# A two-branch encoder layer on eight cores: samples' states loaded as bf16 ahead of time and updated with channels on partitions, instead of being turned by TensorE

**Trace summary.** One profiled execution on the slowest core, in us unless ns is written; L12 is line 12 of the kernel. 1 busy time (PEld: TensorE's weight loads), 2 busy tenths in 40 slices (PEclk: granted clock), 3 DMA queues, 4 the chain that ended last, 5 costly groups with the idle time before them and its releaser, 6 DMA issues.

```text
span 1250.7 us, 23787 instructions; the slowest of 8 cores (1238.6 to 1250.7 us)
## 1 busy us (share of the span) xinstructions
PE 1143.8 (91%) x7112; PEld 587.0 (47%) x7112; DVE 871.5 (70%) x1359; ACT 729.8 (58%) x1280; POOL 445.9 (36%) x348
## 2 busy tenths in 40 slices
PE   4868999999999999999979799999999999999865
PEld 3433444444444444444456354555555555555543
DVE  2554886978788787868765487666677766677643
ACT  5344656455473746445545447777777777777532
POOL 4312322313242323224434434444444444444342
PEclk9978999999999999999989699999999999999988
DMA  8999454545455362514463957566756565466232
GB/s 243 166 172 178 131 160 130 135 156 128 153 132 172 97 194 75 145 64 115 136 153 109 275 149 193 146 182 153 177 144 183 163 154 170 143 172 168 81 119 85
DMA packets 210875, 187.70 MB, mean 150 GB/s; under 512 B 83225, under 2 KB 185197, under 8 KB 208574
## 3 DMA queue, kind: packets, MB, share of 16 engines
q1 hardware_dynamic: 193806, 170.44, 47.3%
q0 software_dynamic: 16944, 15.73, 8.5%
HBM read 112.44 MB, written 69.36 MB: 145 GB/s over the span
## 4 chain that ended last, share of the span: by engine, by line
PE 66%; DVE 9%; issue 8%; ACT 8%; DMA 6%; SPq 1%; POOL 1%; DVEq 0%; ACTq 0%; POOLq 0%
PE R L656 16%; PE MO L1541 9%; PE MO L1550 9%; PE R L1450 7%; DVE acc L967 5%; PE R L627 4%; PE R L628 4%; PE R L1471 3%; DMA Wx<-w_in 2%; PE R L1502 2%; PE R L1512 2%; DMA XF<-xp 2%; ACT raw L794 2%; PE R L1483 1%; PE R L1559 1%
## 5 line engine op out<-in xcount | busy, mean ns | idle before, releaser
L967 DVE SCALAR_TENSOR_TENSOR acc<-raw,cst,acc 128x512 f32<-128x512 bf16 (+1 forms) x324 | 277.4, 861 | 71.3 <-ACT raw L794 31.4
L656 PE MATMUL R<-xT,Wx 128*128 128x512 bf16 (+1 forms) x864 | 194.2, 373 | 9.2 <-ACT raw L794 7.6
L1099 POOL TENSOR_TENSOR aTr<-mx,ug 128x512 bf16<-128x512 f32 (+1 forms) x72 | 86.8, 1206 | 317.8 <-DVE mx L1007 317.7
L1852 POOL TENSOR_TENSOR XR<-XR,nf_bc 128x1024 f32<-128x1024 f32 x34 | 80.0, 2354 | 286.6 <-ACT XR L1663 286.6
L656 PE MATMUL R<-xT,Wg 128*128 128x512 bf16 (+1 forms) x576 | 133.3, 376 | 8.8 <-DVE ug L1000 7.1
L656 PE MATMUL R<-xT,Wu 128*128 128x512 bf16 (+1 forms) x576 | 130.3, 369 | 10.2 <-DVE ug L1000 10.2
L1541 PE MATMUL MO<-Wo,aT 128*128 128x512 bf16 x544 | 129.9, 382 | 0.1
L656 PEld LDWEIGHTS R<-xT,Wx 128*128 128x128 bf16 x864 | 81.1, 99 | 95.3 <-issue 18.9
L1550 PE MATMUL MO<-Wo,bT 128*128 128x512 bf16 x544 | 125.1, 383 | 0.6 <-DVE XR L1745 0.6
L786 ACT ACTIVATE acc<-R,cst 128x512 f32<-128x512 f32 (+1 forms) x108 | 81.2, 752 | 75.5 <-PE R L656 72.1
L767 ACT COPY VS<-R 128x1024 f32<-128x1024 f32 x34 | 34.2, 1013 | 142.2 <-PE R L628 142.2
(11 more groups left out here) (250 smaller groups left out, 2008.5 us busy)
## 6 DMA issues: line engine op xcount, KB each, us to landing
XF<-xp SPq DMA_DIRECT2D x32, 512.0 KB, 4.9
XR<-xp SPq DMA_DIRECT2D x32, 512.0 KB, 4.0
yp<-XR SPq DMA_DIRECT2D x32, 512.0 KB, 2.7
actd<-actb SPq DMA_DIRECT2D x96, 128.0 KB, 1.9
aT<-atd SPq DMA_DIRECT2D x17, 512.0 KB, 4.9
xtd<-xT SPq DMA_DIRECT2D x8, 1024.0 KB, 7.4
atd<-aTr SPq DMA_DIRECT2D x64, 128.0 KB, 3.7
xT<-xtd SPq DMA_DIRECT2D x8, 1024.0 KB, 6.3
```

Of the source, the lines that this page charges most:

```text
L656: ins = nc.tensor.matmul(P[:, 0:T], lhsT=W[:, kk, c * 128:(c + 1) * 128], rhs=X[:, kk, 0:T], start=(kk == 0), stop=(kk == 7))
L967: ins = nc.vector.scalar_tensor_tensor(out=A, in0=src, scalar=cwb[:, p, k:k + 1], in1=A, op0=ALU.mult, op1=ALU.add)
L1099: aT_ready.inc(nc.gpsimd.tensor_tensor(out=aTr[h % 4][:, 0:T], in0=mx[:, h % 2, 0:T], in1=ug[h % 2][:, 0:T], op=ALU.mult))
L1852: fin_ready.inc(nc.gpsimd.tensor_tensor(out=XR[(t - 2) % 3][:], in0=XR[(t - 2) % 3][:], in1=nf_bc[:], op=ALU.mult))
```

**Old kernel.**

- median of 3 runs: 1256.85 us (1256.17 to 1343.83)
- the profiled execution: 1251.73 us, span of its slowest core 1250.7 us
- TensorE matmul, busy: 1143.8 us (91%)
- VectorE / ScalarE / GpSimd, busy: 871.5 (70%) / 729.8 (58%) / 445.9 us (36%)
- 1147 to 1161 us, one tile of the steady second phase: TensorE / VectorE / ScalarE / GpSimd busy: 13.73 / 11.37 / 10.57 / 6.86 us of 14.00; granted clock 1.00
- 1133 to 1147 us, TensorE busy: 13.73 us of 14.00
- 1190 to 1200 us, granted clock of TensorE: 0.66 (1.00 from 1170 to 1190 us)
- transposing loads of the second phase, 1,280 rows of 256 bf16 each: 17, landing after 8.0 to 8.2 us (median)

**Computes.**

```python
def mixer_layer(x, conv_state, h0, ...):
    h = rms_norm(x, norm_in_w) @ w_in
    u, v, g, z, xbc, dt_raw = jnp.split(h, SPLITS, axis=-1)
    a_out, vn = gmlp_branch(u, v, g, ...)
    b_out, h_last, new_conv = mamba_branch(z, xbc, dt_raw, conv_state, h0, ...)
    y = x + jnp.concatenate([a_out, b_out], axis=-1) @ w_out
    return y, vn, h_last, new_conv

def ssd_scan(x, dt, a, bm, cm, h0, chunk):      # chunk = 64
    ...
    xdt = x * dt[..., None]
    cb = jnp.einsum('bclgn,bcsgn->bclsg', cm, bm)
    y_diag = jnp.einsum('bclsg,bclsge,bcsgep->bclgep', cb, l_dec, xdt)
    states = jnp.einsum('bclgn,bclge,bclgep->bcgepn', bm, decay_to_end, xdt)
    chunk_decay = jnp.exp(a_cum[:, :, -1])
    def step(h, inp):
        s, d = inp
        return h * d[..., None, None] + s, h
    h_last, h_in = lax.scan(step, h_init, (states over chunks, chunk_decay over chunks))
    y_off = jnp.einsum('bclgn,bcgepn,bclge->bclgep', cm, h_in, jnp.exp(a_cum))
    return y_diag + y_off, h_last
```

**Change tried.** The samples' states exist twice. Two casting stores of GpSimd's queue in the first phase write all four states as bf16 to a new tensor `hsd`; four transposing loads at tiles 17, 19, 21 and 23 bring them as `hSb`, one tile for each sample, for the `yo` matmuls. The f32 states are loaded into `SS` as they lie in memory, channels on partitions, two at tile 28 and two at tile 32. There GpSimd multiplies them by the decays, which `sample_decays` has put into the matching order, and VectorE adds the new part; for that `state_sample` exchanges the two operands of the state matmul, so that eight matmuls of 128 columns give channels on partitions. The result is stored from the same place. Between the state matmuls of the two samples stands the first half of the previous tile's output matmuls. Only the prompt's last state is still turned, by `state_out`; its copy goes to room left by the weights `Wz`. The new semaphores and the buffer names are left out below.

```diff
                         carry(m, 1)
                     if m < 8 and h in (2, 4):
                         scaled(2 * m + (h == 4))
+                    if m == 6 and h in (5, 7):
+                        q = slice(2 * (h == 7), 2 * (h == 7) + 2)
+                        st_hs.inc(nc.gpsimd.dma_start(out=hsd[q], in_=sssm[q]))
                     if 2 <= m < 6 and h in (5, 7):
                         k = 2 * (m - 2) + (h == 7)
                         st_woa.inc(nc.gpsimd.dma_start(out=wod[k], in_=w_out[128 * k:128 * k + 128, :]))
...
         Mt = [sb("Mt%d" % i, (128, 2048), BF16) for i in range(2)]
         CBm = [sb("CBm%d" % i, (128, 2, 128), BF16) for i in range(2)]
         xdd = [sb("xdd%d" % i, (128, D), BF16) for i in range(2)]
-        hTf = [sb("hTf%d" % i, (128, D), F32) for i in range(3)]
-        hTb = [sb("hTb%d" % i, (128, D), BF16) for i in range(2)]
+        hTf = sb("hTf", (128, D), F32)
+        hTb = sb("hTb", (128, D), BF16)
+        hSb = [sb("hSb%d" % i, (128, D), BF16) for i in range(NS)]
+        cdj = sb("cdj", (128, NS, 8), F32)
         ye = [sb("ye%d" % i, (128, 512), F32) for i in range(2)]
         bT = [sb("bT%d" % i, (128, 8, 128), BF16) for i in range(2)]
         XR = [sb("XR%d" % i, (128, D), F32) for i in range(3)]
 
-        SS, SSo = [[xT[b][:].rearrange("p k t -> p (k t)").bitcast(F32)[:, q * 1024:(q + 1) * 1024].rearrange("p (j n) -> p j n", n=128)
-                    for q in range(2)] for b in (1, 0)]
+        xTf = [b[:].rearrange("p k t -> p (k t)").bitcast(F32) for b in xT]
+        SS = [xTf[1 - q // 2][:, q % 2 * 1024:q % 2 * 1024 + 1024].rearrange("p (j n) -> p j n", n=128) for q in range(NS)]
+        SSp = Wz.rearrange("p k n -> p (k n)").bitcast(F32)[:, 0:1024]
         nf_bc = sb("nf_bc", (128, D), F32)
...
         def states(t):
 
             if t < 32:
-                return [(t, 0, 0, slice(0, 128))]
-            return [(32 + 2 * (t - 32) + q, 1 + q, q, slice(64 * q, 64 * q + 64)) for q in range(2)]
-
-
-        H_START = {0: 1, 32: 66, 33: 67, 34: 72, 35: 73}
+                return [(t, slice(0, 128))]
+            return [(32 + 2 * (t - 32) + q, slice(64 * q, 64 * q + 64)) for q in range(2)]
 
         def h_add(n, g):
-            return (2 * n + 2 if n < 32 else {32: 68, 33: 70, 34: 74, 35: 76}[n]) + g
+            return 2 * n + 2 + g
 
         def pe_scan():
             P = [R0[:, 0:512], R0[:, 512:1024]]
...
                 yd_full.inc(ins)
                 read_Y[0] = (b_ready, 2 * t + g + 1)
                 pe.wait_ge(*read_Y[1])
-                for n, _, hb_, tq in states(t):
-                    pe.wait_ge(hTb_ready, 2 * n + g + 1)
+                for n, tq in states(t):
+                    if n < 32:
+                        pe.wait_ge(hTb_ready, 2 * n + g + 1)
+                    else:
+                        pe.wait_ge(ld_hs, 64)
+                    hT = hTb if n < 32 else hSb[n - 32]
                     w = tq.stop - tq.start
                     for q in range(4):
                         k = 4 * g + q
-                        ins = nc.tensor.matmul(R2[:, 512 + q * 128 + tq.start:512 + q * 128 + tq.stop], lhsT=hTb[hb_][:, k * 128:(k + 1) * 128],
+                        ins = nc.tensor.matmul(R2[:, 512 + q * 128 + tq.start:512 + q * 128 + tq.stop], lhsT=hT[:, k * 128:(k + 1) * 128],
                                                rhs=xbc[f % 2][:, 10 + g, 128 * r + tq.start:128 * r + tq.start + w], start=True, stop=True)
                 yo_full.inc(ins)
                 read_Y[1] = (yoe_ready, 2 * t + g + 1)
...
             def state(t):
                 f, r = t // 2, t % 2
                 pe.wait_ge(xdd_ready, t + 1)
-                for n, _, _, tq in states(t):
-                    for g in range(2):
-                        pe.wait_ge(*read_P[g])
-                        st_full.inc(nc.tensor.matmul(P[g], lhsT=xtok[f % 2][tq, r, 1024 + g * 128:1152 + g * 128],
-                                                     rhs=xdd[t % 2][tq, g * 512:(g + 1) * 512], start=True, stop=True))
-                        read_P[g] = (h_done, h_add(n, g))
+                for g in range(2):
+                    pe.wait_ge(*read_P[g])
+                    st_full.inc(nc.tensor.matmul(P[g], lhsT=xtok[f % 2][:, r, 1024 + g * 128:1152 + g * 128],
+                                                 rhs=xdd[t % 2][:, g * 512:(g + 1) * 512], start=True, stop=True))
+                    read_P[g] = (h_done, h_add(t, g))
+
+            def state_sample(t, q):
+
+                f, r = t // 2, t % 2
+                pe.wait_ge(xdd_ready, t + 1)
+                n, tq = states(t)[q]
+                for g in range(2):
+                    pe.wait_ge(*read_P[g])
+                    for j in range(4 * g, 4 * g + 4):
+                        ins = nc.tensor.matmul(P[g][:, j % 4 * 128:j % 4 * 128 + 128], lhsT=xdd[t % 2][tq, j * 128:(j + 1) * 128],
+                                               rhs=xtok[f % 2][tq, r, 1024 + g * 128:1152 + g * 128], start=True, stop=True)
+                    st_full.inc(ins)
+                    read_P[g] = (h_done, h_add(n, g))
 
             def gram(t, b):
                 pe.wait_ge(b_ready, 2 * t + 2)
...
                 b_full.inc(ins)
                 read_O[c] = (xb_ready, 2 * t + c + 1)
 
-            def turn(src, full, reader):
-
+            def state_out():
+
+                pe.wait_ge(h_done, h_add(31, 1))
                 for b in range(2):
                     pe.wait_ge(*read_P[b])
                 for j in range(8):
-                    ins = nc.tensor.matmul(R0[:, j * 128:(j + 1) * 128], lhsT=src(j), rhs=identF[:], start=True, stop=True)
-                full.inc(ins)
-                read_P[0] = read_P[1] = reader
-
-            def state_in(q):
-                pe.wait_ge(ld_ss[q % 2], 16 * (q // 2 + 1))
-                turn(lambda j: SS[q % 2][:, j, :], init_full, (h_done, H_START[32 + q]))
-
-            def state_out(n, buf):
-                pe.wait_ge(h_done, h_add(n, 1))
-                turn(lambda j: hTf[buf][:, j * 128:(j + 1) * 128], fin_full, (ss_ready, n - 31 + 1))
+                    ins = nc.tensor.matmul(R0[:, j * 128:(j + 1) * 128], lhsT=hTf[:, j * 128:(j + 1) * 128], rhs=identF[:], start=True, stop=True)
+                fin_full.inc(ins)
+                read_P[0] = read_P[1] = (ss_ready, 1)
 
             cb(0, 0)
             for zb in range(4):
...
                 if t >= 1:
                     out_a(t - 1, 1)
                     gram(t - 1, 1)
-                if t < 34:
+                if t < 32:
                     state(t)
+                elif t < 34:
+                    state_sample(t, 0)
                 if t >= 1:
                     out_b(t - 1, 0)
+                if 32 <= t < 34:
+                    state_sample(t, 1)
+                if t >= 1:
                     out_b(t - 1, 1)
                 if t == 31:
-                    state_out(31, 0)
-                    state_in(0)
-                    state_in(1)
-                if t == 32:
-                    state_out(32, 1)
-                    state_out(33, 2)
-                    state_in(2)
-                    state_in(3)
-                if t == 33:
-                    state_out(34, 1)
-                    state_out(35, 2)
+                    state_out()
 
         def act_scan():
             def silu_z(m, zb, B):
...
 
             def state_copy(t):
 
-                for n, hf_, hb_, _ in states(t):
-                    for g in range(2):
-                        act.wait_ge(h_done, H_START[n] if n == 0 or n > 31 else h_add(n - 1, g))
-                        if t > 0:
-                            act.wait_ge(yo_full, 2 * (t - 1) + g + 1)
-                        hTb_ready.inc(nc.scalar.copy(out=hTb[hb_][:, g * 512:(g + 1) * 512], in_=hTf[hf_][:, g * 512:(g + 1) * 512]))
+                for g in range(2):
+                    act.wait_ge(h_done, 1 if t == 0 else h_add(t - 1, g))
+                    if t > 0:
+                        act.wait_ge(yo_full, 2 * (t - 1) + g + 1)
+                    hTb_ready.inc(nc.scalar.copy(out=hTb[:, g * 512:(g + 1) * 512], in_=hTf[:, g * 512:(g + 1) * 512]))
 
             def rstd2(t):
                 src, dst, ready = sg2[t % 2], rs2[t % 2], rs2_ready
...
                 if t + 1 < 32:
                     state_copy(t + 1)
                 if t == 31:
-                    ss_copy(31)
-                    state_copy(32)
-                if t == 32:
-                    ss_copy(32)
-                    ss_copy(33)
-                    state_copy(33)
+                    state_turned()
                 if 2 <= t < 32:
                     final(t - 2)
-                if t == 33:
-                    ss_copy(34)
-                    ss_copy(35)
 
         def dve_scan():
             def y_half(t, g):
...
                 diag_ready.inc(nc.vector.tensor_reduce(out=sg2[t % 2], in_=dgj[:], axis=AX.X, op=ALU.add))
 
             def state_add(t):
```

(79 more changed lines are left out.)

**Forecast.** TensorE was taken to bound the second phase until tile 30, then serial turns and PSUM copies the last 80 us. 8.1 + 14.2 + 5.1 + 3.0 + 1 = 31.4 us off 1256.85 gave 1226 us, range 1218 to 1237.

**Effect.** New time over old: 0.9745, so faster.

The kernel after took 1227.0 us (median; 1223.71 to 1258.75), the kernel before in the same comparison 1259.11 us. The ratio is 0.9745, with a 95% interval of 0.9724 to 0.9766: 32 us of 1256.

The account below looks back on a forecast made before the run.

Parts of the forecast that it names:

- First stop: From 1171.55 to the square at 1182.66: one turn and ScalarE's copy stay, about 8.1 us go.
- Second stop: From the turn at 1201.51 to the matmul at 1215.71: goes whole, 14.2 us; tile 33 needs only long-loaded states.
- Third stop: From 1228.73 to 1233.84, near the end of the kernel: goes whole, 5.1 us.
- The order and the clock: Tiles 32 and 33: interleaved output matmuls fill VectorE waits, 1.7 and 1.3 us; faster output matmuls at 1195.96, 1 us.
- The transfers, counted as nothing: Second phase until tile 30: four transposing loads and first-phase casting stores use queues with idle time, so cost nothing.

**Why the prediction was right, and where it was off.**

**The sum.** Forecast was 1226 us (31.4 us less), measured 1227.0, ratio 0.9745. The main cause is what was forecast: TensorE's turns of the samples' states and the PSUM copies chained to them stood one behind the other on the path that sets the end, and the change takes them away. With the four inbound turns put back, and only these, the last stretch of the kernel (from the prompt's turn to the end) grows from 47.0 to 62.2 us; with the four outbound turns put back, to 56.8 us. Those are 15.2 and 9.8 us of the 32.1 us by which the stretch had shrunk. With the new order of the matmuls undone it is 5.5 us longer. That is 30.5 us; 1.3 us are the ScalarE copy that lies on the path only where an outbound turn is followed by an inbound one, and 0.3 us are left unassigned. The total came closer than its terms did: the turns were put some 0.5 us too high and the order with the clock 1.4 us too low.

**First stop: the two inbound turns after the prompt's state, with their copies and a cast, 8.1 us forecast.** From the prompt's turn to the next square of the final norm on ScalarE it is 11.11 us before and 2.79 after: 8.3 us. Right.

**Second stop: two outbound and two inbound turns between tiles 32 and 33, 14.2 us forecast.** The chain lost all of the turns, but 0.9 us of tile 33's matmuls, formerly done while TensorE waited for a copy, now stand on it: from the output matmuls to the first product of tile 33 it is 1.09 us instead of 14.65, so 13.6 us. Nearly right.

**Third stop: two outbound turns after tile 33, 5.1 us forecast.** With all four outbound turns put back, each pair takes 5.05 us of the chain, and the stretch grows by 9.8 us. Right but for 0.3 us.

**The order and the clock, 3.0 and 1 us forecast: too small.** Half of the output matmuls was to fill TensorE's waits for VectorE's adds (1.7 us at tile 32, 1.3 at tile 33), and of the 2.1 us that a low clock cost sixteen output matmuls (5.55 us instead of 3.45) only half was counted. With the samples' state matmuls together again the kernel took 1232.3 us and the last stretch was 5.5 us longer; with the new order alone in the kernel before it was 4.9 us shorter. The waits were sized well: 1.4 us at tile 32 and 1.5 at tile 33 on the slowest core of the first of these two kernels. The rest there, 2.8 us, is the clock: sixteen output matmuls at 5.85 instead of 3.45 us, and 0.4 us in the state matmuls ahead of them. The chains of the kernels before and after say the same: from the square to tile 33 they lose 3.8 us and inside tile 33 another 1.6, so 5.4 us where 4.0 were forecast. The term that was mis-sized is the clock. In the kernel before, too, it can be seen: six cores ran the sixteen output matmuls in 5.25 to 5.70 us and two in 3.56, as the low clock came and went ahead of them there, and these two have the shortest last stretches (77.5 and 77.7 us).

**How the clock came back.** It did not stay up everywhere. In the kernel after, four of eight cores still drop, to 0.57 to 0.59 from 8 to 12 us after the start of the prompt's turn. Core 5 in stretches of 4 us (busy us of TensorE, its weight loads, VectorE, ScalarE and GpSimd, then the granted clock, DMA share, GB/s), and below it three rows of its timeline:

```profile
1178.00:1182.00 4.00, 2.68 (x27) 1.27 (x25) 2.83 (x5) 3.72 (x8) 0.28 (x1) 1.00 0.00 0
1182.00:1186.00 4.00, 3.68 (x33) 2.29 (x34) 3.17 (x3) 3.60 (x9) 4.00 (x2) 0.72 0.27 109
1186.00:1190.00 4.00, 4.00 (x29) 2.07 (x27) 3.72 (x7) 1.70 (x3) 4.00 (x3) 0.86 0.48 138
```

```profile
1184.97 2.96 PE L1562 MATMUL MO<-Wo,aT 128*128 128x512 bf16 x8
...
1186.87 1.91 DVE L1737 TENSOR_TENSOR Mt<-Mt,CBm 128x1024 bf16<-128x1024 bf16 x1
...
1188.70 0.68 DVE L1743 TENSOR_TENSOR XR<-MO,XR 128x512 f32<-128x512 f32 x1
```

Yet all cores end 47.0 to 47.1 us after that turn. At this place VectorE is the last to finish (3.72 of 4 us busy): it is on a product of its own (L1737) until 1188.7 and adds the matmuls' result (L1743) only then, so eight output matmuls of 2.96 instead of 1.90 us delay nobody. With both samples' state matmuls together, all eight cores run at a low clock where sixteen output matmuls are on the path, and the stretch spreads from 51.6 to 54.1 us. The granted clock takes two levels here, 1.2 and 2.4 GHz (0.50 and 1.00 in the rows), and means between them are read as stretches that hold a change. By the Trainium skill, "TensorE: Matmul & The Clock Gate", section "What's actually happening", the gate passes half or all of the pulses, and the low state is that of an idle or cold array. The rows agree on the two levels. For the rest they agree in part: the drop above follows 4 us with TensorE busy for 2.68, that of the kernel with both together 4 us with 1.63, so gaps, but not an idle engine. Nor do such gaps decide it alone: 4 to 8 us after the start of the prompt's turn TensorE was busy for 2.36 or 2.37 us on every core of the kernel after, and only four of them dropped. What decides between the cores stays open.

**The transfers, counted as nothing.** Borne out as far as the runs resolve it. Without the casting stores and with plain loads from other rows of memory in place of the transposing ones the kernel took 1224.08 us, ratio 0.9748. In the two first traces the prompt's turn began 3.7 us later after the change (mean 1169.9 against 1166.2), which looked like their price. But in this kernel it began at 1171.7 us, and at 1170.0 in the kernel with the inbound turns back, which has no such transfers either; with them, in the kernel with the outbound turns back, at 1168.0: the difference does not follow the transfers. A price of one or two us is not excluded: the mean over all cores is 1218.2 us in the kernel after (three runs, 1216.9 to 1219.8) and 1216.5 without the transfers (four runs, 1214.8 to 1218.8).

**What to carry to other kernels.**

- When transposes by TensorE share one PSUM tile with the copies that empty it, their price is the sum of turn and copy, not TensorE's busy time: four turns of 1.8 to 2.0 us, four copies of 1.0 to 1.2 us and a cast, with the hand-overs between the engines, made a stop of 14.2 us. Look for data that is known long ahead and let a load bring it in the layout that is needed; for what is produced late, exchange the operands of the matmul so that it comes out as memory wants it.
- If the first of two matmul groups must be consumed before the second can be written, put independent matmuls between them. They fill the wait and keep a low clock off the path, and here the second effect was as large as the first (2.8 us against 2.9, on one core).
- Measure such a change from a fixed instruction near the end. In the kernel after, the stretch from there agreed to 0.1 us on eight cores, while the time ahead of it differed by 12 us. In the kernel before it spread over 3.5 us, with the clock drops on the path.

**What I had not expected of the hardware.**

- The same low clock cost either 2.4 us or nothing, by what it hit: matmuls on the path, or matmuls that VectorE's work hid.
- A large transposing load landed later than a plain one of more bytes on the same queue. In the kernel after, the transposing loads hold 1,280 rows of 256 bf16 each (640 KB); these are their row and that of the plain loads beside them (count, KB each, median us to landing):

```profile
XF<-actd SPq DMA_DIRECT2D x9, 768.0 KB, 5.9
...
XF<-actd SPq DMA_TRANSPOSE x9, 8.6
```

  The Trainium skill, "Advanced Engine Details and Errata", section "X-Bar Transpose (TRN2)", calls transposing transfers as fast as regular ones; these rows show otherwise, though other transfers ran at the same time. The four small ones of the change (1,024 rows of 128) come close to it: they landed after 5.4 us (median), and the plain loads of 256 KB put in their place after 5.1. TensorE never waited for these four.
